# Hybrid decoder trunk: order of the attention pieces within the projection steps, and the activation tables of a layer

## The edit

On ScalarE, the evacuation of a batch of transposes is a call for one batch; batch 0 of a group stays where both were, batch 1 comes one step later, ahead of the evacuation of the projection. At the head of each layer the table set that holds both the exponential and the logarithm is loaded by name. The SiLU of the convolved rows moves from step 8 to step 10. On TensorE, the scores of the next group are issued ahead of the transposes of this one, batch 1 of the transposes is issued between the two halves of the next projection, and the first mLSTM scores move from step 10 to behind the loop.

```diff
--- before.py
+++ after.py
@@ -742,12 +742,11 @@
                                              accum_out=rs[:, g, 0, p * n + c:p * n + c + 1])
                 ins.then_inc(s_ex, 1)
 
-            def attn_turned(l, g):
-                for p in range(2):
-                    act.wait_ge(s_tp, 6 * l + 2 * g + p + 1)
-                    if g:
-                        act.wait_ge(s_pv, 3 * l + g)
-                    act.copy(PT[:, p * 512:p * 512 + 512], ps[6][:, :]).then_inc(s_te, 1)
+            def attn_turned(l, g, p):
+                act.wait_ge(s_tp, 6 * l + 2 * g + p + 1)
+                if g:
+                    act.wait_ge(s_pv, 3 * l + g)
+                act.copy(PT[:, p * 512:p * 512 + 512], ps[6][:, :]).then_inc(s_te, 1)
 
             def attn_out(l, g):
                 act.wait_ge(s_pv, 3 * l + g + 1)
@@ -758,6 +757,7 @@
                              ps[7][:, 0:256].rearrange("p (c t) -> p c t", c=2)).then_inc(s_fo, 1)
 
             for l in range(DEPTH):
+                act.preload_act_table_set("natural_log_exp_and_others")
                 square_sums(2 * l)
                 if l == 0:
 
@@ -795,6 +795,8 @@
                         act.activation(DX[:, k % 2, :], DX[:, k % 2, :], ACT.Exp, scale=-1.0).then_inc(s_dx, 1)
                     if k >= 8 and k - 8 < 3:
                         attn_exp(l, k - 8)
+                    if 9 <= k:
+                        attn_turned(l, k - 9, 1)
                     evacuate(l, k + 2)
                     if k == 4:
 
@@ -809,8 +811,8 @@
                     if 9 <= k:
                         attn_out(l, k - 9)
                     if k >= 8 and k - 8 < 3:
-                        attn_turned(l, k - 8)
-                    if k == 8:
+                        attn_turned(l, k - 8, 0)
+                    if k == 10:
                         act.wait_ge(s_cv, 4 * CK * (l + 1))
                         act.activation(MC[:, :, :], MC[:, :, :], ACT.Silu).then_inc(s_mc, 1)
 
@@ -1383,7 +1385,7 @@
                 pe.wait_ge(w_loaded[slot_of[u]], LOADED * turn_of[u])
                 return ring[:, slot_of[u] * SLOT:slot_of[u] * SLOT + k * n].rearrange("p (k n) -> p k n", k=k)
 
-            def project(l, i):
+            def project(l, i, between=None):
 
                 s = i // 2
                 pe.wait_ge(s_hTl, 8 * l + 4)
@@ -1398,6 +1400,8 @@
                             ins = three(o, wh[:, k, v], wl[:, k, v], hTh[:, k, :], hTl[:, k, :], k == 0, k == KD - 1)
                         else:
                             ins = three(o, hTh[:, k, v], hTl[:, k, v], wh[:, k, :], wl[:, k, :], k == 0, k == KD - 1)
+                    if f == 0 and between is not None:
+                        between()
                 ins.then_inc(s_pp, 1)
 
             def level(l, k):
@@ -1451,15 +1455,14 @@
                                     start=False, stop=True, skip_group_check=True)
                 ins.then_inc(s_S, 1)
 
-            def attn_turn(l, g):
+            def attn_turn(l, g, p):
                 pe.wait_ge(s_pn, 3 * l + g + 1)
-                for p in range(2):
-                    if 2 * g + p:
-                        pe.wait_ge(s_te, 6 * l + 2 * g + p)
-                    for b in range(4):
-                        v = (4 * p + b) * P
-                        ins = pe.transpose(ps[6][:, b * P:(b + 1) * P], PP[g % 2][:, v:v + P], ident[:, :])
-                    ins.then_inc(s_tp, 1)
+                if 2 * g + p:
+                    pe.wait_ge(s_te, 6 * l + 2 * g + p)
+                for b in range(4):
+                    v = (4 * p + b) * P
+                    ins = pe.transpose(ps[6][:, b * P:(b + 1) * P], PP[g % 2][:, v:v + P], ident[:, :])
+                ins.then_inc(s_tp, 1)
 
             def attn_apply(l, g):
 
@@ -1508,7 +1511,7 @@
                         for t in range(T):
                             ins = pe.transpose(ps[7][0:NH, 64 + t * P:64 + (t + 1) * P], aa[:, t, :], ident[:, :])
                         ins.then_inc(s_aT, 1)
-                    project(l, k + 2)
+                    project(l, k + 2, (lambda: attn_turn(l, k - 9, 1)) if k >= 9 else None)
                     if k == 3:
 
                         pe.wait_ge(s_g, T * (l + 1))
@@ -1530,20 +1533,18 @@
                         level(l, k)
                     if k >= 9:
                         attn_apply(l, k - 9)
-                    if 8 <= k < 11:
-                        attn_turn(l, k - 8)
                     if 7 <= k < 10:
                         attn_scores(l, k - 7)
-                    if k == 10:
-
-                        pe.wait_ge(s_mc, l + 1)
-                        pe.wait_ge(s_lc, LEVELS * (l + 1))
-                        for h in range(NH):
-                            c, p = h // 2, h % 2
-                            r = slice(DH * p, DH * p + DH)
-                            ins = pe.matmul(ps[2 + p][:, c * SEQ:(c + 1) * SEQ], MC[r, 2 + c, 0:P], MC[r, c, :],
-                                            start=True, stop=True)
-                        ins.then_inc(s_qk, 1)
+                    if 8 <= k < 11:
+                        attn_turn(l, k - 8, 0)
+                pe.wait_ge(s_mc, l + 1)
+                pe.wait_ge(s_lc, LEVELS * (l + 1))
+                for h in range(NH):
+                    c, p = h // 2, h % 2
+                    r = slice(DH * p, DH * p + DH)
+                    ins = pe.matmul(ps[2 + p][:, c * SEQ:(c + 1) * SEQ], MC[r, 2 + c, 0:P], MC[r, c, :],
+                                    start=True, stop=True)
+                ins.then_inc(s_qk, 1)
 
                 pe.wait_ge(s_ex, 3 * (l + 1))
                 for h in range(NH):
```

## The program it belongs to

```python
for l in range(DEPTH):
    h = rmsnorm(x, attn_norm[l])
    (hq, hf, hi, hg, mq, mk, mv, mi, mf, mo, fq, fk, fv, ff) = jnp.split(h @ w_in[l], split_idx, axis=-1)
    o_hg = hgrn2_mixer(hq, hf, hi, hg, lb_all[l], hgrn_norm[l])
    o_ml = mlstm_mixer(mq, mk, mv, mi, mf, mo, mlstm_conv[l], mlstm_b_i[l], mlstm_b_f[l], mlstm_norm[l])
    o_fx = fox_mixer(fq, fk, fv, ff, fox_b_f[l])
    x = x + jnp.concatenate([o_hg, o_ml, o_fx], axis=-1) @ w_out[l]
    h = rmsnorm(x, ffn_norm[l])
    x = x + (swiglu(h, ...) if l % 2 == 0 else moe_swiglu(h, ...))

# fox_mixer, per block of 128 queries: softmax, then the values
s = einsum('bhqd,bhkd->bhqk', qb, k) * scale + cb[..., None] - c[:, :, None, :]
p = softmax(where(kpos <= qpos, s, -inf)); o = einsum('bhqk,bhkd->bhqd', p, v)
# mlstm_mixer: q and k are silu(causal_conv(...)), w = (q k^T) * exp(gates)
# hgrn2_mixer: log f = log(lb + (1-lb) sigmoid(fz)), scores with exp of cumulated log f
```

## The kernel as it stood

| what | before |
|---|---|
| median of 3 runs (lowest to highest) | 1571.19 us (1570.28 to 1573.03) |
| the profiled execution: its time / its span | 1573.09 us / 1571.3 us |
| busy: TensorE, VectorE, ScalarE, GpSimd | 94%, 74%, 62%, 6% |
| chain that ended last: TensorE, VectorE, ScalarE | 88%, 5%, 4% |
| layer 0 projection and mixers | about 15 to 152 us |
| layer 0 output projection and dense SwiGLU | about 152 to 385 us |
| layer 1 projection and mixers | about 398 to 539 us |
| experts | about 598 us to the end |

### Its profile

How to read it: one execution, slowest core, us unless ns; L and a number is a source line. 1 busy time by engine, 2 the same in 40 slices (tenths; PEclk the granted TensorE clock), 3 DMA queues, 4 the chain that set the end, 5 groups by cost and what they waited for, 6 DMA issues and landing times.

```text
span 1571.3 us, 21095 instructions
## 1 busy us (share of the span) xinstructions
PE 1480.6 (94%) x8033; PEld 1258.3 (80%) x8033; DVE 1166.0 (74%) x921; ACT 972.8 (62%) x863; POOL 92.7 (6%) x103
## 2 busy tenths in 40 slices
PE   7989799997998969999999999999999999999993
PEld 6987499997988748888888888888888888888882
DVE  4883445454576347888888888888888889889884
ACT  6454244443646226777777777777777777777772
POOL 4221000000031121000000000000000000000001
PEclk9999899999899989999999999999999999999997
DMA  8431586534333167999999999999999999999983
GB/s 260 162 108 55 177 319 214 188 117 151 108 108 108 55 218 273 391 376 370 394 373 374 394 375 371 394 380 370 394 385 363 394 373 376 394 386 361 394 329 107
DMA packets 211785, 449.19 MB, mean 286 GB/s; under 512 B 12884, under 2 KB 37016, under 8 KB 211736
## 3 DMA queue, kind: packets, MB, share of 16 engines
q1 hardware_dynamic: 210584, 444.31, 77.9%
q0 software_dynamic: 1152, 4.19, 0.8%
HBM read 433.80 MB, written 14.68 MB: 285 GB/s over the span
## 4 chain that ended last, share of the span: by engine, by line
PE 88%; DVE 5%; ACT 4%; issue 1%; DMA 1%; POOL 0%; DVEq 0%; POOLq 0%; ACTq 0%; SPq 0%
PE bank L1369 26%; PE bank L1371 26%; PE bank L1370 26%; PE bank L1593 2%; PE bank L1580 2%; PE bank L1677 2%; ACT winh L711 1%; PE bank L1494 1%; DVE QD L993 1%; PE bank L1421 1%; ACT XN L679 1%; DVE low L1221 1%; DVE winl L961 0%; DVE SC L1002 0%; PE bank L1378 0%
## 5 line engine op out<-in xcount | busy, mean ns | idle before, releaser
L1221 DVE TENSOR_TENSOR low<-raw,high 128x2048 fp32r<-128x2048 f32 x336 | 768.8, 2297 | 112.2 <-ACT high L878 112.2
L878 ACT CAST high<-raw 128x2048 fp32r<-128x2048 f32 x336 | 644.0, 1917 | 178.1 <-PE bank L1371 178.1
L1369 PE MATMUL bank<-high,xeh 128*128 128x512 f32 x896 | 353.5, 395 | 0.0
L1371 PE MATMUL bank<-high,xel 128*128 128x512 f32 x896 | 349.5, 390 | 0.0
L1370 PE MATMUL bank<-low,xeh 128*128 128x512 f32 x896 | 348.8, 389 | 0.0
L1371 PEld LDWEIGHTS bank<-high,xel 128*128 128x128 f32 x896 | 168.2, 188 | 35.8
L1370 PEld LDWEIGHTS bank<-low,xeh 128*128 128x128 f32 x896 | 168.4, 188 | 33.7
L1369 PEld LDWEIGHTS bank<-high,xeh 128*128 128x128 f32 x896 | 168.3, 188 | 33.5
L1369 PE MATMUL bank<-high,hdh 128*128 128x512 f32 x448 | 175.0, 391 | 0.0
L1371 PE MATMUL bank<-high,hdl 128*128 128x512 f32 x448 | 174.4, 389 | 0.0
L1370 PE MATMUL bank<-low,hdh 128*128 128x512 f32 x448 | 174.4, 389 | 0.0
(11 more groups left out here) (288 smaller groups left out, 1967.7 us busy)
## 6 DMA issues: line engine op xcount, KB each, us to landing
raw<-in_moe_w_gate_dram SPq DMA_DIRECT2D x112, 1024.0 KB, 7.6
raw<-in_moe_w_up_dram SPq DMA_DIRECT2D x112, 1024.0 KB, 8.0
raw<-in_moe_w_down_dram SPq DMA_DIRECT2D x112, 1024.0 KB, 7.6
ring<-in_w_in_dram SPq DMA_DIRECT2D x10, 2048.0 KB
dring<-in_dense_w_gate_dram SPq DMA_DIRECT2D x5, 2048.0 KB
dring<-in_dense_w_up_dram SPq DMA_DIRECT2D x5, 2048.0 KB
dring<-in_dense_w_down_dram SPq DMA_DIRECT2D x5, 2048.0 KB
ring<-in_w_in_dram SPq DMA_DIRECT2D x8, 1024.0 KB
```

The source lines that it names most:

```text
L878: act.copy(high[:, q % SPLIT, :], raw[:, q % RAW, :]).then_inc(s_hi, 1)
L1221: dve.tensor_tensor(low[:, q % SPLIT, :], raw[:, q % RAW, :], high[:, q % SPLIT, :].bitcast(F32), ALU.subtract).then_inc(s_lo, 1)
L1369: pe.matmul(o, xh, wh, start=first, stop=False)
L1371: return pe.matmul(o, xl, wh, start=False, stop=last)
```

## On the chip

The edit saved 1.0% of the run time.

| what | before | after |
|---|---|---|
| median (lowest to highest) | 1572.11 us (1570.28 to 1573.29) | 1556.6 us (1554.87 to 1557.37) |
| ratio to before, 95% interval | | 0.9898 (0.9885 to 0.9911) |
| span of the profiled execution | 1571.3 us | 1555.6 us |
| TensorE busy | 1480.6 us, 94% | 1477.0 us, 95% |
| ScalarE busy, instructions | 972.8 us, 863 | 952.6 us, 847 |

The change makes the kernel 1.0% faster: 15.5 us by the medians, 16.0 by the ratio, 15.7 by the two spans. ScalarE loses 16 instructions and 20.2 us of work: these are table loads of 1.28 us, 22 before and 6 after.

The account below looks back on a forecast made before the run. The prediction took TensorE to own the chain in the projection stages, stopping for its neighbours. Reordering at 3.6 us per layer (7.2) plus tables at about 2.8 us made 10 us in total: 1561 us, range 1556.5 to 1566.

Parts of the forecast that it names:

- TensorE never rests in the expert phase: Expert phase, two thirds of the run: untouched by the change, so time saved earlier should reach the end whole.
- The reordering is worth 3.6 us per layer: Two projection stages, worked out on layer 0: new order removes TensorE's waits, 3.6 us per layer, 7.2 for both.
- three steps: Successive loop steps from the first softmax of layer 0: 2.5 us less 0.66, about 1.5, and 0.6 us saved.
- the third: Loop step after the transposes at 126.14 in layer 0: another wait of 0.6 us falls away.
- The first step: After layer 0's first softmax (111.2): scores start at once, projection begins 2.5 us earlier, 0.66 returned to the batch inside.
- the first moved projection: Projection after layer 0's first softmax: forecast to begin near 114.3 instead of 116.75.
- the range: Whole kernel: 1556.5 to 1566 us, since the granted clock in the gaps may move either way.
- The tables are worth nothing in layer 0 and 2.8 us in layer 1: Table loads: layer 0's lie under TensorE's matmuls; layer 1 loses four on ScalarE's chain, 5.1 us, capped at about 2.8.
- The cap that the forecast named: Head of layer 1: first scores must follow two projections of 6 us each, limiting the table gain to about 2.8 us.
- the first sum: The reordering's 3.6 us per layer, said to contain already the SiLU no longer delaying the second softmax.
- The late mLSTM scores may stretch the tail: Each layer's tail: late mLSTM scores and SiLU cost more than steps gain, clock drops; 1576 us, slower given 0.02.

## Afterwards

### Why the prediction was right in kind and too small

The main cause of the 15.5 us is the order of the work around the attention: with it alone, without the table set, the kernel still ran at 0.9914 of the time before, 13.5 us of the gain. It acts by removing nearly all of the 4.35 us per layer in which TensorE waited, between the first softmax and the output projection: 3.2 us for ScalarE's evacuations of transposes and 1.2 us for VectorE's normalisation.

**"TensorE never rests in the expert phase, so what is saved earlier arrives whole": right.** TensorE is busy in 300.00 us of 300.00 before and after; the lead was 14.7 us at layer 1's output projection and 15.7 at the end.

**"The reordering is worth 3.6 us per layer": the step that failed; the mechanism was right, the size too small.** In layer 0, where the clock stayed up in both kernels, it measured 5.43 us. Three things taken back one at a time account for it. With the second batch of transposes put back behind the first, 2.9 us of layer 0's gain went; with the scores put back behind the first batch, 1.2 us; with the SiLU and the first mLSTM scores put back, 1.1 us: 5.2 us together.

The forecast gave three steps 1.8 us (a start 2.5 us earlier, less 0.66 for the batch inside the projection), 1.5 and 0.6 us. These make 3.9 us, and not the 3.6 that it wrote: 0.3 us of the miss is the addition. Measured from one evacuation of a projection to the next, the three steps took 11.65, 12.03 and 9.99 us before and 9.53, 10.00 and 7.85 after; 1.06 us of the third is the mLSTM score matmuls, which only moved. That is 2.1, 2.0 and 1.1 us.

What was mis-sized in all three is the second batch inside a projection. The first step charged 0.66 us for it, the time of a batch that stands between waits, and the third counted only the wait that went (0.6 us), as if the batch cost the same in its new place. Measured from the first matmul of a projection to its evacuation, the projection took 5.97 us before and 6.20 us with the batch in it: 0.23 us, 0.4 us less than charged, three times per layer, 1.3 us. Two effects make the 0.23. A batch inside a projection lengthens it by 0.41 to 0.44 us (6.20 against 5.79 where transposes stand ahead of the projection in both, 6.41 against 5.97 where scores do). And a projection behind transposes takes 0.2 us less than one behind scores (5.79 against 5.97), which the new order has each time. A last 0.2 us comes from the two groups of mLSTM scores, which now follow each other (the second took 0.45 us after, 0.65 where it stood apart). 0.3, 1.3 and 0.2 are the 1.8 us missing; step by step this fits within 0.1 us.

The start of the first moved projection was forecast nearly right: 114.3, and 114.71 measured in a trace that ran 0.3 us late at that point.

**The granted clock, which the forecast left to the range, was a gain of its own in layer 1.** With the old order the clock fell to the lower level for a moment inside this stretch in three of four cases (layer 1 of the kernel before, and both layers with the table set alone; one trace of each kernel). Each of the three took about 42.3 us instead of 40.86, 1.4 to 1.6 us more. In the changed kernel and four variants of the new order, two layers each, it fell in none of ten. It fell in step 8 or 9, while TensorE stood for the evacuation of a batch or just after. That the waits cause the fall is not shown: in layer 0 of the kernel before the same waits stood at the same place and the clock stayed up, and so it did with the second batch put back, where TensorE still waited for 2.3 us per layer.

**"The tables are worth nothing in layer 0 and 2.8 us in layer 1": right in place, and near in size by luck.** The head of layer 1 took 38.69 us with the automatic loads and 35.04 us without: 3.65 us, and the same within 0.02 us in every other kernel with or without them. Layer 0's head did not move (70.17 and 70.16 us). With the table set alone the kernel ran at 0.9981, 3.0 us faster. But the forecast priced waits alone, and TensorE's idle time there fell by only 2.1 us (3.44 to 1.31). The other 1.5 us are a fall of the clock that both kernels with the automatic loads had in this place and none of the five without them; the forecast did not count it. How much of the waits the loads let through changed from step to step: at the second to the sixth evacuation the lead over the kernel before had grown by 0.95, 2.44, 0.72, 4.99 and 3.65 us. Of the 4.99 us, 3.4 are waits and 1.6 the clock; the next step gave 1.3 us back, as TensorE waits for VectorE there after and did not before. The cap that the forecast named, two projections ahead of the first scores, was not varied by itself.

The Trainium skill, in "ScalarE: Activation LUTs", section "What ACT_TABLE_LOAD costs", puts a load at about 1283 ns and adds a drain of about 1380 ns to every switch. The load agrees (1.28 us in every row). The drain does not show in this case: two functions in a row start 0.66 us apart without a load between them (409.08 and 409.74 after) and 1.95 us with one (414.35 and 416.30 before), a difference of 1.29 us; the measurement decides. The Trainium skill, in the section "Table sets: the hidden batching unit" of the same page, names one set that holds both logarithm and exponential; here the saving came only once that set was loaded by name, as the kernel before loaded a table at every turn from one of the two functions to the other, four times on the chain of layer 1's head.

**"The SiLU no longer delays the second softmax, which the first sum contains": right, and it was worth 1.1 us in layer 0 with the move of the mLSTM scores.** Put back, it puts two loads and itself (3.6 us) ahead of the exponentials, and the evacuation behind them releases TensorE late.

**"The late mLSTM scores may stretch the tail": did not happen.** VectorE had finished with them before the value matmuls needed them: in the changed kernel the second group of scores ends at 141.31 and the values start at 144.13, with nothing but TensorE's own matmuls between.

The forecast sum was 3.6 + 3.6 + 2.8 = 10.0 us. With the measured sizes it is 5.4 + 5.4 for the order, 1.9 more in layer 1 (of which the clock is 1.6), 3.65 for the tables (of which the clock is 1.5), less 0.7 elsewhere: 15.7 us. What stays open is where the other clock falls come from: stretches of about 3.4 us of lower clock move about between kernels in parts that no edit touched, each costs or spares 1.5 us, and single traces differ by one or two of them. For the same reason the 3.1 us of clock in this sum are what two traces show, and not a sure part of every run.

### What to carry to other kernels

When one engine carries the chain and hands a buffer back and forth with another, put the second half of the exchange into the middle of the next long piece of independent work: the wait goes (here 0.7 to 1.8 us each time), and the piece costs no more than its own time amid matmuls (0.41 to 0.44 us against 0.59 to 0.66 between waits). To price such a change, measure the idle time of the bounding engine over the whole stretch (here 4.35 us per layer) as well as adding up the waits one by one: a sum of 3.6 us below the idle time that the order removes whole is a sign of a term that is off. Where two functions of ScalarE alternate, count the table loads on the chain, name a set that holds both, and load it where ScalarE waits anyway. A gain that agrees with the forecast in total should still be split into waits and busy time: here a fall of the clock made up for waits that were priced too high.

### What the runs showed of the hardware

- A batch of four transposes takes 0.59 to 0.66 us between waits and 0.44 us amid the matmuls of a projection, and lengthens that projection by 0.41 to 0.44 us. A projection behind transposes takes 5.79 us, the same projection behind scores 5.97 us.
- The granted clock fell to the lower level at TensorE's waits in steps 8 and 9 (the longest of a layer 1.8 to 2.0 us) in three of four layers with the old order, and in none of ten with shorter waits or none; at the head of layer 1 it fell in both kernels with a wait of 3.4 us and in none of five with one of 1.3 us. Where it fell in steps 8 and 9, three groups of matmuls of 0.47, 0.47 and 1.06 us took 0.85, 0.85 and 1.83 us.
- A table load costs the next function 1.29 us, no more than its own duration.
